# Front transposes, latent evictions and modulation products moved, and the latent projections split into fp32r parts, in a two-block transformer layer

## The diff under test

The query and key transposes of the first three token tiles move in front of the last eighth of the first projection, those of the last tile follow it; ACT and DVE share their evictions and make them before the last tile's latents are scaled. The latents' transposes move behind the first scores, into the three banks of the modulation rows, and ACT evicts them instead of DVE, in round 0. In rounds 1 to 6 ACT rounds the evicted latents and the weights of the latent projections to fp32r, GpSimd subtracts to get the low parts, and the projections are three fp32r products each. Modulation products 4 and 5 move into rounds 6 and 7, product 6 between the second and third token tile of the projections. The load of `w_o` waits for the last projection, as its place holds the high parts.

```diff
-        w_qb = sb(W_QB, 3, 768)
-        w_kvb = sb(W_KVB, 2, 1024)
...
+        CQ_HI, CQ_LO = ([place(f"r_cq{part}{j}", o + j * S, S, F32R)[:, :] for j in range(5)] for part, o in (("h", 16384), ("l", Z)))
+        W_RAW = place("qb_raw", W_QB, 2304, F32), place("kv_raw", W_KVB, 2048, F32)
+        w_qb, w_kvb = (view(W_RAW[i][:, :], 3 - i) for i in range(2))
+        W_HI = place("r_qbh", 18944, 2304, F32R), place("r_kvh", 21248, 2048, F32R)
+        W_LO = place("r_qbl", W_QB, 2304, F32R), place("r_kvl", W_KVB, 2048, F32R)
+        wqb_hi, wkv_hi = (view(W_HI[i][:, :], 3 - i) for i in range(2))
+        wqb_lo, wkv_lo = (view(W_LO[i][:, :], 3 - i) for i in range(2))
+        W_HALF = [(i, slice(h * n, (h + 1) * n)) for i, n in ((0, 1152), (1, 1024)) for h in range(2)]
...
+                    if half == 1 and k == KD - 1:
+                        for j in range(5):
+                            b = nb(("T", j), *((("qT_" + "da"[j % 2], j),) if j < 4 else (("kz", 1), ("kz_d", 3))))
+                            for t in range(NT - 1):
+                                pe.wait_ge(*at("zqk", t))
+                                pe.transpose(bank(b)[:, t * P:(t + 1) * P], zqk[:, t, j * P:(j + 1) * P], ident)
...
-            for j in range(10):
-                freed = ("qT_" + "da"[j % 2], j) if j < 4 else ("kz", 3) if j == 4 else ("cT", j - 5)
-                b = nb(("T", j), freed)
-                for t in range(NT):
-                    if j == 0:
-                        pe.wait_ge(*at("zqk", t))
-                    if j == 5:
-                        pe.wait_ge(*at("zc", t))
-                    src = zqk[:, t, j * P:(j + 1) * P] if j < 5 else zr[:, t, (j - 4) * P:(j - 3) * P]
-                    tr = pe.transpose(bank(b)[:, t * P:(t + 1) * P], src, ident)
-                tr.then_inc(*inc("pe_T", j))
+            pe.wait_ge(*at("zqk", NT - 1))
+            for j in range(5):
+                pe.transpose(bank(bank_of["T", j])[:, (NT - 1) * P:S], zqk[:, NT - 1, j * P:(j + 1) * P], ident).then_inc(*inc("pe_T", j))
+
+            def turn_latents(js):
+
+                for j in js:
+                    b = claim(5 + (j - 5) % 3, ("cT", j - 5))
+                    bank_of["T", j] = b
+                    for t in range(NT):
+                        if j == 5:
+                            pe.wait_ge(*at("zc", t))
+                        tr = pe.transpose(bank(b)[:, t * P:(t + 1) * P], zr[:, t, (j - 4) * P:(j - 3) * P], ident)
+                    tr.then_inc(*inc("pe_T", j))
+
...
-            pe.wait_ge(*at("kz", 3))
+            pe.wait_ge(*at("kz", 1))
+            pe.wait_ge(*at("kz_d", 3))
...
             turn[0] = 0
             a_scores(0)
-            for r in range(3):
-                claim(5 + r, ("modrow", r))
+            turn_latents((5, 6, 7))
+            pe.wait_ge(*at("z_a", (3, 1)))
...
                 if b < 7:
                     a_scores(b + 1)
-                if b in (1, 2, 4, 5, 7):
-                    mod_rows((1, 2, 4, 5, 7).index(b))
+                if b == 0:
+                    turn_latents((8, 9))
+                    for r in range(3):
+                        claim(5 + r, ("modrow", r))
+                if b in (1, 2, 4, 5, 6, 7):
+                    mod_rows((1, 2, 4, 5, 6, 7).index(b))
                 for i in range(4):
                     x = nb(("At", b, i), ("ptA_" + "da"[i % 2], (b, i)), banks=5)
                     pe.wait_ge(*at("Ap", (b, i)))
...
             pe.wait_ge(*at("cT", 4))
-            pe.wait_ge(*at("w_qb"))
-            pe.wait_ge(*at("w_kvb"))
+            pe.wait_ge(*at("wq_l", 3))
+            pe.wait_ge(*at("cTl", 4))
             turn[0] = 0
             for t in range(NT):
...
                     for k in range(3):
-                        mm = pe.matmul(bank(x, 384), cqT[:, k, t * P:(t + 1) * P], w_qb[:, k, c * 384:(c + 1) * 384],
-                                       start=(k == 0), stop=(k == 2))
+                        c_ = slice(t * P, (t + 1) * P)
+                        mm = split_product(bank(x, 384), CQ_HI[k][:, c_], CQ_LO[k][:, c_], wqb_hi[:, k, c * 384:(c + 1) * 384],
+                                           wqb_lo[:, k, c * 384:(c + 1) * 384], k == 0, k == 2)
...
                     x = nb(("kv", t, c), ("kv_" + "ad"[c], t), banks=5)
                     for k in range(2):
-                        mm = pe.matmul(bank(x), cqT[:, 3 + k, t * P:(t + 1) * P], w_kvb[:, k, c * HALF:(c + 1) * HALF],
-                                       start=(k == 0), stop=(k == 1))
+                        c_ = slice(t * P, (t + 1) * P)
+                        mm = split_product(bank(x), CQ_HI[3 + k][:, c_], CQ_LO[3 + k][:, c_], wkv_hi[:, k, c * HALF:(c + 1) * HALF],
+                                           wkv_lo[:, k, c * HALF:(c + 1) * HALF], k == 0, k == 1)
                     mm.then_inc(*inc("pe_kv", (t, c)))
-            for k in range(5, KD - 1):
-                mod_rows(k)
+                if t == 1:
...
+            def turned_queries():
+
+                eng.wait_ge(*at("qcols"))
+                for j in (1, 3):
+                    eng.wait_ge(*at("pe_T", j))
+                    copy(qTa[:, j, :], bank(bank_of["T", j]), scale=qcolA).then_inc(*inc("qT_a", j))
+                eng.wait_ge(*at("pe_T", 4))
+                for e in range(2):
+                    copy(kz[64 * e:64 * e + 64, 0, :], bank(bank_of["T", 4])[0:64, :],
+                         scale=col2[0:64, C_AK:C_AK + 1]).then_inc(*inc("kz", e))
+
+            def turned_latents(js):
+
+                for j in js:
+                    eng.wait_ge(*at("pe_T", 5 + j))
+                    copy(cqT[:, j, :], bank(bank_of["T", 5 + j]), scale=col1[:, C_CQ + j:C_CQ + j + 1]).then_inc(*inc("cT", j))
...
+                if t == NT - 1:
+                    turned_queries()
                 eng.wait_ge(*at("z_d", (t, 2)))
...
-            eng.wait_ge(*at("qcols"))
...
+                if b == 0:
+                    turned_latents((0, 1, 2))
                 if b < 7:
                     a_exp(b + 1)
+                if b == 0:
+                    turned_latents((3, 4))
+                for j in ((), (0, 1, 2), (3, 4))[b] if b < 3 else ():
+                    eng.wait_ge(*at("cT", j))
+                    copy(CQ_HI[j], cqT[:, j, :]).then_inc(*inc("cTh", j))
+                if 3 <= b < 7:
+                    i, c = W_HALF[b - 3]
+                    eng.wait_ge(*at(("w_qb", "w_kvb")[i]))
+                    copy(W_HI[i][:, c], W_RAW[i][:, c]).then_inc(*inc("wq_h", b - 3))
                 for i in (1, 3):
...
+                if t == NT - 1:
+                    for j in (0, 2):
+                        eng.wait_ge(*at("pe_T", j))
+                        ve.tensor_scalar(qTa[:, j, :], bank(bank_of["T", j]), qcolA, None, ALU.mult).then_inc(*inc("qT_d", j))
+                    eng.wait_ge(*at("pe_T", 4))
+                    for e in range(2):
+                        ve.tensor_scalar(kz[64 * e:64 * e + 64, 1, :], bank(bank_of["T", 4])[64:128, :],
+                                         col2[64:128, C_AK:C_AK + 1], None, ALU.mult).then_inc(*inc("kz_d", 2 + e))
                 eng.wait_ge(*at("zsqC", t))
...
-            for j in (0, 2):
-                eng.wait_ge(*at("pe_T", j))
-                ve.tensor_scalar(qTa[:, j, :], bank(bank_of["T", j]), qcolA, None, ALU.mult).then_inc(*inc("qT_d", j))
-            for j in range(5):
-                eng.wait_ge(*at("pe_T", 5 + j))
-                ve.tensor_scalar(cqT[:, j, :], bank(bank_of["T", 5 + j]), col1[:, C_CQ + j:C_CQ + j + 1], None, ALU.mult).then_inc(*inc("cT", j))
...
+            for j in range(5):
+                eng.wait_ge(*at("cTh", j))
+                eng.tensor_tensor(CQ_LO[j], cqT[:, j, :], CQ_HI[j].bitcast(F32), ALU.subtract).then_inc(*inc("cTl", j))
+            for n, (i, c) in enumerate(W_HALF):
+                eng.wait_ge(*at("wq_h", n))
+                eng.tensor_tensor(W_LO[i][:, c], W_RAW[i][:, c], W_HI[i][:, c].bitcast(F32), ALU.subtract).then_inc(*inc("wq_l", n))
...
+            sp.wait_ge(*at("pe_kv", (3, 1)))
             sp.dma_start(w_o, I["w_o"].rearrange("a (k p) n -> p (a k) n", p=P)).then_inc(*inc("w_o", 0, 16))
```

More of the change, by code:

```diff
@@ L67 @@
     "act_stats": "ssq1 rs1s sqBq sqBk st2s sqA sqG rO2 ssq2 rs2s ssq3 rs3s rsAs rsMs ssq4 rs4s ssq5 rs5s",
-    "act_front": "csil xT_h wi_h z_a zsqA zsqC stA_s stC_s zc qT_a kz",
-    "act_window": "Ae Aes ptA_a oTa modrow",
+    "act_front": "csil xT_h wi_h z_a zsqA zsqC stA_s stC_s qT_a kz zc cT",
+    "act_window": "cTh wq_h Ae Aes ptA_a oTa modrow",
     "act_latent": "qb_a kv_a kr_ready qh kh Be ptB oTb",
@@ L77 @@
     "dve_setup": "csil0 ones cols0 cols cols2 bvec qcols",
-    "dve_front": "xT_l wi_l z_d zqk qT_d cT",
+    "dve_front": "xT_l wi_l z_d zqk qT_d kz_d",
     "dve_window": "As negA esA0 Aden Arec Ap ptA_d sumA",
@@ L81 @@
     "dve_router": "x1 rs2h h2 h2T_d h2lo lgx lgm lgs lgr aff topk sel slots pos posT",
+    "pool_front": "cTl wq_l",
```

(12 more changed lines are left out.)

## The computation

```python
h = rms_norm(x, ln1_g)                          # x: 512 x 1024
z = h @ w_in                                    # 1024 x 1440
q_a, k_a, v_a, c_q, c_kv, k_rope = split(z)     # 512, 128, 128, 384, 256, 32 columns
q_a, k_a = rms_norm per head of 64
o_a = window_gqa(q_a, k_a, v_a, rel_bias, sink) # 8 heads, 2 key heads, blocks of 128, keys of 3 blocks
q  = rms_norm(c_q,  cq_norm_g)  @ w_qb          # 384 -> 768
kv = rms_norm(c_kv, ckv_norm_g) @ w_kvb         # 256 -> 1024
o_b = softmax attention over all 512 keys with 8 heads of 64 + 32, from q, kv and k_rope
x = x + concat(rms_norm(o_a), rms_norm(o_b)) @ w_o
x = x + expert_choice_ffn(rms_norm(x))          # 16 experts, 64 tokens each, 1024 x 1024 weights
# second block, with shifts, scales and gates from:
mod = [silu(c), silu(c_ctx)] @ w_mod + b_mod    # 1024 x 6144, 25 MB
x = x + ga1 * mlstm(modulate(x), modulate(ctx))
x = x + ga2 * conv_glu(modulate(x))
out = rms_norm(x, g_final)
```

## The kernel as it stood

| | |
|---|---|
| median of 3 runs | 1560.69 us (1559.26 to 1561.72) |
| the profiled execution's own time | 1559.61 us |
| its span in the profile | 1557.8 us |
| PE, DVE, ACT, POOL busy | 1459.2, 616.2, 490.8, 69.4 us |
| window attention, first scores to last value product | 89.06 to 149.70 us |
| latent projections on PE | 149.63 to 179.0 us |
| PE busy in 89.0 to 98.5, granted clock | 7.02 of 9.50 us, 0.59 |
| PE busy in 114.4 to 130.2, granted clock | 11.83 of 15.80 us, 1.00 |
| PE busy in 179 to 191, granted clock | 8.17 of 12.00 us, 0.80 |

### Profiler output for the unedited kernel

The page is one execution under the profiler, slowest core; times in us unless marked ns, Lnnn a source line. Parts: engine busy times, 40 slices in busy tenths (PEclk is TensorE's granted clock), DMA queues, the critical chain, the costliest instruction groups (busy, mean ns, idle before and its releaser), DMA issues.

```text
span 1557.8 us, 17583 instructions
## 1 busy us (share of the span) xinstructions
PE 1459.2 (94%) x7133; PEld 956.3 (61%) x7133; DVE 616.2 (40%) x1188; ACT 490.8 (32%) x904; POOL 69.4 (4%) x96
## 2 busy tenths in 40 slices
PE   8988988998999999999996999988898999999998
PEld 6855466454433433333323899966686888888886
DVE  5366666334122222122115542125675443254325
ACT  6355376331001101100103412357734333123321
POOL 2000000000000000000001200000001101000100
PEclk9989999999999999999998999989999999999999
DMA  7477350427999999999995122140021332233211
GB/s 231 81 306 280 131 208 1 149 104 283 423 420 422 421 421 421 421 421 422 421 421 201 41 89 75 55 162 1 10 86 54 109 108 76 87 108 108 101 35 54
DMA packets 82738, 310.27 MB, mean 199 GB/s; under 512 B 7188, under 2 KB 43309, under 8 KB 55906
## 3 DMA queue, kind: packets, MB, share of 16 engines
q1 hardware_dynamic: 80656, 305.34, 50.2%
q10 hardware_dynamic: 1202, 2.15, 1.2%
q0 software_dynamic: 800, 1.66, 0.3%
HBM read 303.35 MB, written 5.78 MB: 198 GB/s over the span
## 4 chain that ended last, share of the span: by engine, by line
PE 73%; DMA 14%; DVE 6%; ACT 5%; issue 1%; SPq 0%; DVEq 0%; ACTq 0%
PE ps L433 13%; PE ps L434 13%; PE ps L435 13%; PE ps L805 13%; DMA sb<-in_w_gate 5%; DMA sb<-in_w_up 5%; PE ps L663 4%; DMA sb<-in_w_down 2%; PE ps L932 1%; PE ps L757 1%; DMA raw<-in_a_w_in 1%; ACT sb L1068 1%; PE ps L530 1%; PE ps L574 1%; PE ps L620 1%
## 5 line engine op out<-in xcount | busy, mean ns | idle before, releaser
L805 PE MATMUL ps<-sb 128*64 128x512 f32 x1536 | 352.5, 599 | 15.7 <-DMA sb<-in_w_gate 5.4
L805 PEld LDWEIGHTS ps<-sb 128*64 128x64 f32 x1536 | 102.9, 136 | 222.2 <-issue 178.6
L1068 ACT ACTIVATE sb<-ps 128x512 f32<-128x512 f32 (+4 forms) x176 | 90.7, 530 | 342.5 <-PE ps L757 88.3
L434 PE MATMUL ps<-r_fl,r_top 128*128 128x512 f32 x344 | 135.1, 393 | 0.0
L435 PE MATMUL ps<-r_act,r_low 128*128 128x512 f32 x344 | 134.8, 392 | 0.0
L433 PE MATMUL ps<-r_act,r_top 128*128 128x512 f32 x344 | 134.3, 390 | 0.0
L2096 DVE TENSOR_TENSOR r_low<-raw,r_top 128x2048 fp32r<-128x2048 f32 x33 | 74.2, 2289 | 78.7 <-ACT r_top L1068 78.7
L1874 DVE TENSOR_TENSOR sb<-sb,ps 128x512 f32<-128x512 f32 x64 | 43.7, 687 | 139.6 <-PE ps L794 139.6
L433 PE MATMUL ps<-r_low,r_h 128*128 128x256 f32 x288 | 82.5, 287 | 1.0 <-ACT sb L1068 1.0
L1068 ACT ACTIVATE r_top<-raw 128x2048 fp32r<-128x2048 f32 x33 | 61.4, 1907 | 69.7 <-PE ps L435 69.7
L434 PE MATMUL ps<-r_low,r_h 128*128 128x256 f32 x288 | 82.3, 286 | 0.0
(11 more groups left out here) (396 smaller groups left out, 2382.4 us busy)
## 6 DMA issues: line engine op xcount, KB each, us to landing
sb<-in_w_gate SPq DMA_DIRECT2D x64, 1024.0 KB, 25.3
sb<-in_w_up SPq DMA_DIRECT2D x64, 1024.0 KB, 26.0
sb<-in_w_down SPq DMA_DIRECT2D x64, 1024.0 KB, 26.4
sb<-in_w_mod SPq DMA_DIRECT2D x16, 1536.0 KB, 9.1
raw<-in_f_w_up SPq DMA_DIRECT2D x22, 1024.0 KB, 7.6
raw<-in_a_w_in SPq DMA_DIRECT2D x12, 1024.0 KB, 5.4
raw<-in_f_w_down SPq DMA_DIRECT2D x5, 2048.0 KB, 7.8
raw<-in_w_in SPq DMA_DIRECT2D x3, 1440.0 KB, 16.5
```

Of the source, the lines that this page charges most:

```text
L434: pe.matmul(o, a_hi, b_lo, start=False, stop=False)
L805: mm = pe.matmul(PS[64 * hf:64 * hf + 64, b * HALF:(b + 1) * HALF], lhsT(k), ring[c % RINGN][:, kk, hf * HALF:(hf + 1) * HALF], start=(k = ...
L1068: return act_(o, i_, ACT.Identity, bias=bias, scale=scale)
```

## A guess before measuring

No engine is full where the change acts; one dependent PE-DVE-ACT cycle paces the window attention. Front +2.9, cycle +6.6, chain -1.5, modulation products -1.9 sum to +6.1 us: 1566.5 us, range 1561 to 1572.

## Timing with the edit

The edit cost 0.54% of the run time.

The changed kernel takes 1568.51 us (median of 5 runs, 1567.34 to 1572.95) against 1561.47 us for the kernel before on the same chip (5 runs, 1559.26 to 1562.38): a ratio of 1.0054, 95% interval 1.0041 to 1.0068, so 8.4 us slower (6.4 to 10.6). The ratio is taken over all runs; the two medians alone differ by 7.0 us. Each kernel was profiled in one execution. The profiled execution took 1568.51 us, its span is 1566.7 us against 1557.8.

The account below looks back on a forecast made before the run.

Parts of the forecast that it names:

- The cycle of the window attention: Rounds 1 to 6: ACT work between exponentials and evictions lengthens each round by its own length, 6.6 us in all.
- The estimate for the weights: Rounds 1 to 6: ACT's four halves of weights take 4.0 us, estimated from 1.06 us for 1,024 columns.
- the strongest way to the other side: ACT's copies fall into its waits, front gain, 1.5 and 1.9 us remain: 1555 us; faster by over 0.2% had chance 0.12.
- The front: Before round 1: scores start near 86.5 instead of 89.06, first transposes near 97.9 instead of 94.70, round 0 ends 2.9 us later.
- The projections: Latent projections: fp32r saves PE some 5.5 us, but DVE's normalising chain ends them; that chain starts 1.5 us sooner relative to them.
- The modulation products: Gap before the heads' transposes: the modulation products that leave it give back 1.9 us; spread into rounds they fill idle PE only.
- The later stages: Everything behind the projections and heads: these stages shift along.

## Review

### Why the prediction was right

The kernel got slower by 8.4 us (6.4 to 10.6), forecast were 6; the main cause is the one that was named. ACT's nine roundings stand between a round's exponentials and the evictions that the round's value products wait for, and lengthen the cycle by about their own length.

- **The cycle of the window attention.** The step said: scores, DVE's maxima, ACT's exponentials, ACT's evictions, value products, next scores, so what is put on ACT between exponentials and evictions is paid in full; estimated 6.6 us. It measured 6.88 us from the scores of round 2 to round 7. In round 3 the rounding takes 1.06 us, the time from the first exponential to the evictions grows from 2.51 to 3.56 us, the round from 7.87 to 8.92. Shown by itself: these nine roundings alone, added to the kernel before and read by nobody, made it 9.1 us slower (ratio 1.0058, 1.0038 to 1.0078).
- **How much of the 6.6 us is luck.** Rounds 3, 4 and 5 grew by 1.05, 1.05 and 0.80 us, about the length of their roundings. Rounds 1 and 2 grew by 1.3 us more than theirs: parts of them ran at a lower granted clock (0.83 and 0.89 over the rounds; the value products of round 1 took 1.69 us instead of 1.09). Round 6 grew by 0.07 us only, as the modulation product that moved there came with a granted clock of 1.00 instead of 0.84. These deviations nearly cancel, and over the six rounds the clock is 0.95 in both kernels, so it does not make the net loss. The estimate for the weights, 4.0 us, does not follow from its row either: at 1.06 us for 1,024 columns the four halves, 4,352 columns, come to 4.5 us. They took 3.99.
- **Could they have fallen into ACT's waits?** That was the strongest way to the other side. At the place chosen they could not; taking GpSimd's subtractions out of the changed kernel left it 10.1 us above the kernel before (7.8 to 12.5). Moved behind the round's last eviction the roundings do fit, but GpSimd's subtractions follow them then and hit DVE (below), and nothing was gained (ratio 1.0051). With the subtractions left out as well, the move brought the kernel to 2.8 us above the kernel before (1.1 to 4.5), on the chip on which the 10.1 us were measured, and round 3 to 7.88 us. This last kernel lacks the low parts and is no replacement.
- **The front.** Forecast: scores at 86.5, first exponentials 1.2 us sooner, first transposes at 97.9, round 0 ending 2.9 us later. Measured: 87.72, 0.76, 98.01, 2.37 us. The scores gain 1.34 us, about half of the 2.6 forecast, but PE then stands 3.17 us before the first transposes, because it claims the modulation rows' banks, which ACT's latent evictions free last. With the old front the scores of round 2 came 1.40 us sooner than in the changed kernel; the time of the whole did not show it.
- **The projections.** Forecast: PE saves 5.5 us and none of it counts, as DVE's chain ends the stage; the chain starts 1.5 us sooner. Measured: 5.3 us saved (29.4 to 24.1), 11.24 us of PE waiting for DVE's last rotation, the chain's end 1.38 us sooner relative to the projections' start (from +11.25 to +9.87).
- **The modulation products.** Forecast: their leaving the gap before the heads gives back 1.9 us. Measured: 1.87 (+9.87 at DVE's end, +8.00 at the heads). The number holds, the reason is not shown: with the products put back into that gap and the fp32r projections kept, PE was through with them at 195.14 and the heads still started 0.06 us behind DVE's end (197.40). So the shorter projections suffice for this gain, and to that extent the time saved on PE did count. What the forecast had not: with one more product in the rounds PE waits 1.55 us for a weight in round 7, and that round is 2.0 us longer (7.60 against 5.60). With the products put back where they stood that wait went away, but PE's granted clock was 0.77 in rounds 6 and 7 instead of 1.00, and these took 14.55 us instead of 14.70. This term, which the sum left out, is most of what the forecast, +6.1, lacks to the measured 2.37 + 6.88 + 2.00 - 1.38 - 1.87 = +8.00 at the heads.
- **The later stages.** Forecast: they shift along. From the heads to the experts the shift goes from 8.00 to 7.89 us, to the end of the span to 8.9. No instruction was changed there. Behind the experts the shift is 7.1 us; then eight products took 3.45 us at a granted clock of 0.52, in the kernel before 2.01 us at 1.00, and the shift behind them is 8.7:

```profile
860.59 2.01 PE L858 MATMUL ps<-r_hl,r_mid 128*128 128x512 f32 x8
...
867.82 3.45 PE L882 MATMUL ps<-r_hl,r_mid 128*128 128x512 f32 x8
```

In the executions of the other kernels with parts of the change the same eight took 2.00 to 2.27 us, so this last us looks like a matter of the profiled execution and not of the change; one profile of each kernel does not show it.

### What to carry to other kernels

Before work is moved to an engine that is 32% busy, look at where in its queue it lands: between the producer and the consumer of the cycle that paces the stage it is paid about in full, behind the consumer the same work can be free. Work taken off the busiest engine counts only as far as that engine, and not a chain on another one, ends the stage: here the projections took 5.3 us less of PE and two modulation products left the stretch behind them, but from the projections' start to the heads it took only 3.25 us less (38.03 instead of 41.28), with PE waiting 11.2 us for DVE. And a helper engine's work has to be looked up against the small operations it may hold up, not only against its own idle time.

### What the runs showed of the hardware

GpSimd's subtraction with both inputs in SBUF held up DVE's operations with two SBUF inputs until it ended: an operation on 128x4 took 2.45 us instead of 0.16 and ended 0.02 us after the subtraction that had started 0.20 us before it. DVE's score evictions, with one input in PSUM, kept their time: 0.55 us for 128x384 inside a run of subtractions and without one. The Trainium skill, on the page SBUF — State Buffer, section "Who interferes with whom", says that a DVE instruction with two SBUF inputs contends with a GpSimd instruction that reads SBUF, and that issue order decides which of the two is blocked; the trace agrees, with the subtraction first and 2.45 us for the operation behind it.

A dependent cycle with idle PE between its steps can also pay in PE's clock. In the kernel before, PE idled 2.39 us in round 6, and its 16 value products then took 1.98 us, at a granted clock of 0.69 from 140.5 to 144.0; with modulation products ahead of them in the changed kernel the same 16 took 1.09 us. Not every such gap does it: after 2.78 us of idle time in round 3 of the kernel before the granted clock stayed at 1.00 (114.4 to 130.2). Single rounds of equal code differ by about 1.3 us between these runs with the clock beside them (round 1: 10.21 us at a granted clock of 0.83, 8.88 at 1.00 in the run with the products put back), so a round is compared with its granted clock next to it.
